# Sixteen tokens of the dense expert part become gathered rows, and its second product is turned round

### What does this kernel compute?

```python
sc = jnp.einsum('thjd,hjnd->thjn', q, sub_keys)          # tb=128 tokens, 8 heads, 2 halves, 128 keys
s_half, i_half = lax.top_k(sc, K)                        # K = 16
cand = s_half[:, :, 0, :, None] + s_half[:, :, 1, None, :]
cand_idx = i_half[:, :, 0, :, None] * N_KEYS + i_half[:, :, 1, None, :]
top_s, top_pos = lax.top_k(cand.reshape(tb, 8, K * K), K)
idx = jnp.take_along_axis(cand_idx.reshape(tb, 8, K * K), top_pos, axis=-1)
g = jax.nn.softmax(top_s, axis=-1)
h = gelu(jnp.einsum('td,thkd->thk', xb, u[idx]))         # u, v: 16,384 x 1024, f32
out = jnp.einsum('thk,thkd->td', g * h, v[idx])
```

### Which lines change?

Sixteen of the dense tokens (XM, tokens 256 to 271) leave the dense products, whose moving side then has 240 columns in place of 256. They are computed by gathered rows: 8 slots of 16 tokens share a gather of 128 rows, so 16 gathers of u (mu) and 16 of v (mv) do it. Their indices and weights go through DRAM to be laid out anew; their sums over the 8 slots are made by a small product with a selection matrix, into the same banks as the dense result. The v product is turned round: the tile of v is the stationary side, the weights of 240 tokens are the moving side, the result lies by channel and is transposed back to tokens at the end. The order has eleven rows fewer in the first part of the u stage.

```diff
+XM = 16
+MG = P // XM
+TD = HT - XM
+NGRP = TD // NTOK
...
-    for q in range(LATE * UNIT + LAG):
+    for q in range(LATE * UNIT + 3 * XM + 12):
...
+        m = q - LATE * UNIT - 4
+        if 0 <= m < 2 * XM and m % 2 == 0:
+            s.append(("mu", m // 2))
+        if m == 2 * XM - 2:
+            s.append(("mH", 0))
+        if m == 2 * XM + 4:
+            s += [("mhg", 0), ("mw", 0)]
+        if 0 <= m - 2 * XM - 8 < XM:
+            s.append(("mv", m - 2 * XM - 8))
...
-            work += [item] + rows(4 - (n >= 13))
+            work += [item] + rows(3)
...
-    work += [first] + on("sel", 0) + rows(9) + on("oh", 0) + [second] + rows(3) + on("oh", 1) + [keys, columns]
+    work += [first] + on("sel", 0) + rows(6) + on("oh", 0) + [second] + rows(3) + on("oh", 1) + [keys, columns]
...
-        while w < len(work) and spent < 3.44 * (j + 1):
+        while w < len(work) and spent < 3.25 * (j + 1):
...
-                        last = nc.tensor.matmul(PS[(i + 2) % 4][:, 0:HT], ub[:, c, :], T8[:, 1, c, :],
+                        last = nc.tensor.matmul(PS[(i + 2) % 4][:, 0:TD], ub[:, c, :], T8[:, 1, c, XM:HT],
                                                 start=(c == 0), stop=(c == KC - 1))
...
-            def v_half(j, t, n):
-                return nc.tensor.matmul(PS[4 + 2 * t + n][:, :], HBUF[:, j, t * P:(t + 1) * P],
-                                        STREAM[j % NS][:, n * HALF:(n + 1) * HALF], start=(j == 0),
-                                        stop=(j == NKEY - 1), skip_group_check=True)
...
+            def v_chunk(j, c):
+                at = c % 2 * HT
+                return nc.tensor.matmul(PS[4 + c // 2][:, at + XM:at + HT], STREAM[j % NS][:, c * P:(c + 1) * P],
+                                        HBUF[:, j, :], start=(j == 0 and c % 2 == 0), stop=(j == NKEY - 1), skip_group_check=True)
...
+            for c in range(KC):
+                at = c % 2 * HT
+                nc.tensor.matmul(PS[4 + c // 2][:, at:at + XM], XMA[:, c * P:(c + 1) * P], COLS[:, V_SEL:V_SEL + XM],
+                                 start=False, stop=True, skip_group_check=True)
...
+                elif step in ("mu", "mv"):
...
+                    if step == "mu":
+                        stt(row, row, 1.0, YM[:, :], ALU.mult, ALU.mult, accum_out=MH[:, i:i + 1]).then_inc(used, 1)
+                    elif i == 0:
+                        ts(XMA[:, :], row, MHG[:, 0:1], None, ALU.mult).then_inc(used, 1)
+                    else:
+                        dve.wait_ge(used, ROWSEQ[("mv", i - 1)] + 1)
+                        stt(XMA[:, :], row, MHG[:, i:i + 1], XMA[:, :], ALU.mult, ALU.add).then_inc(used, 1)
```

More of the change, by code:

```diff
@@ L38 @@
 NTOK = 4
-NGRP = HT // NTOK
+XM = 16
+MG = P // XM
+TD = HT - XM
+NGRP = TD // NTOK
+LASTV = 3
+ROW_KINDS = "ru", "rv", "mu", "mv"
 FIRSTJ = 64
@@ L54 @@
 V_FFN = V_FIRST + TOPK
-NCOLP = V_FFN + KC
+V_SEL = V_FFN + KC
+NCOLP = V_SEL + XM
 COVER = (0, 2, 16), (2, 4, 8), (4, 8, 4), (8, 16, 2)
@@ L84, in row_stream @@
             s.append(("w", n - 1))
-        if q >= LAG:
+        if LAG <= q < LATE * UNIT + LAG:
             s.append(("rv", q - LAG))
+        m = q - LATE * UNIT - 4
[7 more added lines that the diff above has]
+            s.append(("mv", m - 2 * XM - 8))
         if n < LATE and k == UNIT - 1:
@@ L101, in work_order @@
     place = [0]
+    known = [LATE]
     def rows(m):
         out = []
-        while place[0] < len(stream) and (m or stream[place[0]][0] not in ("ru", "rv")):
+        while place[0] < len(stream) and (m or stream[place[0]][0] not in ROW_KINDS):
             item = stream[place[0]]
-            m -= item[0] in ("ru", "rv")
+            if item[0] == "ru" and item[1] >= known[0] * UNIT:
+                break
+            m -= item[0] in ROW_KINDS
             out.append(item)
@@ L110, in rows @@
         return out
-    place_of_row = lambda: sum(kind in ("ru", "rv") for kind, _ in stream[:place[0]])
     o = many("x", 0, 4) + on("dt", 0) + many("x", 4, 5) + on("dt", 1) + many("cv", 0, 1) + many("x", 5, 6)
@@ L195, in work_order @@
         for q, item in enumerate(many("r", 4 * (n // 2), 4 * (n // 2) + 4)):
-            work += [item] + rows(4 - (n >= 13))
+            work += [item] + rows(3)
             if (n, q) == (13, 1):
-                work += on("ws", 2)
+                work += on("ws", 2) + on("mi", 0)
         work += on("y", n) + rows(2) + on("yc", n) + rows(1)
@@ L211, in work_order @@
             w += 1
-    o += work[w:]
+    o += work[w:] + on("my", 0)
     g = 0
@@ L219, in work_order @@
             o += [("gm", n) for n in range(max(0, g - 3), g) if ("gm", n) not in o]
-        o += on("gl", j) + on("og", g)
-        g += 1
+        o += on("gl", j)
+        if k == 0:
+            o += on("my", 1)
+        if g < NGRP:
+            o += on("og", g)
+            g += 1
         if k == 2:
@@ L225, in work_order @@
         o += rows(1 + (k % 4 == 0))
-    o += on("gm", NGRP - 1) + on("gw", NKEY - 1)
+    o += [("gm", n) for n in range(NGRP) if ("gm", n) not in o] + on("gw", NKEY - 1)
     first, second, keys, columns = pick(LATE)
@@ L229, in work_order, with block_program @@
     for n in range(LATE + 1, NUNIT):
+        known[0] = n
         first, second, keys, columns = pick(n)
         o += rows(14) + [first] + rows(14) + [second] + rows(12) + [keys] + rows(6) + [columns] + rows(18)
-    o += rows(NSLOT * 2 * HB) + many("fin", 0, 2)
+    known[0] = NUNIT
+    o += rows(len(stream)) + many("fin", 0, 2)
     return o
-def block_program(nc, x, x_t, w_in, w_dt, w_out, w_q, keys_t, u, u_t, v, rows, ffn_w, cols, consts, out, away, x_kept):
+def block_program(nc, x, x_t, w_in, w_dt, w_out, w_q, keys_t, u, u_t, v, rows, ffn_w, cols, consts, out, away, x_kept, m_index, m_weight):
     ctx = ExitStack()
@@ L293, in block_program @@
         SCRJ = place[0] // HT
-        HBUF = BIG[:, :].rearrange("p (j t) -> p j t", t=HT)
+        HBUF = BIG[:, 0:NKEY * TD].rearrange("p (j t) -> p j t", t=TD)
         ISELS = SCR[:, 1152:1664].rearrange("p (b j k) -> p b j k", b=HB, j=2)
@@ L314, in block_program @@
         TOPV = SMALL[:, 32:64].rearrange("p (j k) -> p j k", j=2)
-        MX = sb("MX", [P, 2, 2])
         NMX = sb("NMX", [P, 2, 2])
@@ L331, in block_program @@
         KT3 = sb("KT3", [P, 4, HT])
+        YM = SCR[:, 0:DM]
+        XMA = YM
+        MB = SCR[0:XM, 1664:1792].bitcast(I32)
+        MIDX = sb("MIDX", [P, XM], I32)
+        MW, MH = sb("MW", [P, XM]), sb("MH", [P, XM])
+        MHG = SMALL[:, 24 - XM:24]
+        OT = T8[:, 1]
         SQ = KT3[:, :, :].rearrange("p (b a) n -> p b (a n)", b=2)
@@ L401, in block_program @@
         x_away, x_back, masked = sem("x_away"), sem("x_back"), sem("masked")
+        my_full, ym_done, mi_ready, m_away, m_in, mh_ready, mhg_done = (sem(n) for n in (
+            "my_full", "ym_done", "mi_ready", "m_away", "m_in", "mh_ready", "mhg_done"))
+        ot_done, ot_full = sem("ot_done"), sem("ot_full")
         dve_seq, lam_step, lam_act = sem("dve_seq"), sem("lam_step"), sem("lam_act")
@@ L410, in block_program @@
         SQUARES, RES = nth(("qs", "ks")), nth(("R0", "R1"))
-        ROWSEQ = nth(("ru", "rv"))
+        ROWSEQ = nth(ROW_KINDS)
         KW, JS, done = {}, {}, [0, 0]
@@ L428, in block_program @@
         POS = {s: i for i, s in enumerate(ORDER)}
-        rows_until = lambda step: sum(s[0] in ("ru", "rv") for s in ORDER[:POS[step]])
-        FIRST_V = rows_until(("gm", NGRP - 1))
+        rows_until = lambda step: sum(s[0] in ROW_KINDS for s in ORDER[:POS[step]])
+        FIRST_V = rows_until(("gw", NKEY - 1))
         def spaces():
@@ L441, in opened @@
                 return first_of[name] + at, first, guard, end
-            tile = lambda name, at: ("gl", min(FIRSTJ, (first_of[name] + at) // HT - 1))
+            tile = lambda name, at: ("gl", min(FIRSTJ, (first_of[name] + at) // TD - 1))
             early = [
@@ L450, in spaces @@
             return [[opened(*e, tile(e[1], e[2])) for e in early[m]]
-                    + [(m * DM, FIRST_V + 6 + 8 * (m + 1), (vd_full, (m + 1) * DM // HT), ("fin", 1))]
+                    + [(m * DM, FIRST_V + 6 + 8 * (m + 1), (vd_full, -(-(m + 1) * DM // TD)), ("fin", 1))]
                     for m in range(MORE)]
@@ L486, in block_program @@
                 if (RING + m, at) in LAST_IN:
-                    j = at // HT if at // HT < FIRSTJ else FIRSTJ
+                    j = at // TD
                     CLOSED[j] = max(CLOSED.get(j, 0), LAST_IN[(RING + m, at)])
@@ L593, in _ @@
                     sp.wait_ge(hd_full, j - NS + 1)
+                if j == 46:
+                    sp.wait_ge(mi_ready, 1)
+                    sp.dma_start(m_index, MB[:, :]).then_inc(m_away, 16)
+                    sp.dma_start(m_weight, G[0:XM, HB, :]).then_inc(m_away, 16)
+                if j == 48:
+                    sp.wait_ge(m_away, 32)
+                    sp.dma_start(MIDX[:, :], m_index.rearrange("t (g k) -> g t k", k=XM)).then_inc(m_in, 16)
```

(115 more changed lines are left out.)

2 lines of the change are left out of this document (1 added, 1 removed).

### Where does the old version spend its time?

How to read it: one execution, slowest core, us unless ns; L and a number is a source line. 1 busy time by engine, 2 the same in 40 slices (tenths; PEclk the granted TensorE clock), 3 DMA queues, 4 the chain that set the end, 5 groups by cost and what they waited for, 6 DMA issues and landing times.

```text
span 1388.6 us, 16311 instructions
## 1 busy us (share of the span) xinstructions
PE 1364.4 (98%) x5402; PEld 934.3 (67%) x5402; DVE 1082.4 (78%) x2469; ACT 440.1 (32%) x1219; POOL 647.5 (47%) x516
## 2 busy tenths in 40 slices
PE   7999999999999999999999999999999999999999
PEld 5656648566588888888899999995444444444443
DVE  4535445899899999999998899997977677766655
ACT  2533532444412111112787887881000000000000
POOL 0000000823855443433486756774777666645430
PEclk9999999999999999999999999999999999999999
DMA  8322234975999999988799999999999999999997
GB/s 330 137 108 97 117 143 175 375 291 204 412 412 403 399 336 376 324 316 305 289 409 409 405 399 392 382 390 380 363 410 409 409 409 409 410 409 409 410 409 301
DMA packets 121763, 467.69 MB, mean 337 GB/s; under 512 B 13776, under 2 KB 14160, under 8 KB 115152
## 3 DMA queue, kind: packets, MB, share of 16 engines
q0 software_dynamic: 73728, 268.47, 49.7%
q1 hardware_dynamic: 47664, 197.66, 36.7%
q10 hardware_dynamic: 288, 0.52, 0.1%
HBM read 462.67 MB, written 3.93 MB: 336 GB/s over the span
## 4 chain that ended last, share of the span: by engine, by line
PE 71%; DVE 22%; issue 4%; ACT 1%; DMA 0%; SPq 0%; DVEq 0%; ACTq 0%
PE BANKS L953 32%; PE BANKS L929 15%; PE BANKS L729 11%; DVE X L1623 5%; PE BANKS L721 5%; PE BANKS L948 4%; DVE BIG L1434 2%; DVE BIG L1426 2%; DVE UV L1618 1%; DVE BIG L1618 1%; DVE BIG L1428 1%; DVE SMALL L1431 1%; DVE BIG L1449 1%; DVE SMALL L1423 1%; PE BANKS L701 1%
## 5 line engine op out<-in xcount | busy, mean ns | idle before, releaser
L1665 POOL DMA_INDIRECT UV<-u,IDX x173 | 217.6, 1258 | 376.6 <-DVE IDX L1495 244.4
L1665 POOL DMA_INDIRECT UV<-v,IDX x178 | 232.0, 1303 | 161.3 <-DVE X L1623 107.7
L1623 DVE SCALAR_TENSOR_TENSOR X<-UV,HG,X 128x1024 f32<-128x1024 f32 x178 | 228.4, 1283 | 33.9 <-DMA UV<-v,IDX 31.6
L1618 DVE SCALAR_TENSOR_TENSOR UV<-UV,Y 128x1024 f32<-128x1024 f32 x173 | 210.0, 1222 | 34.5 <-DMA UV<-u,IDX 34.0
L929 PE MATMUL BANKS<-T 128*128 128x256 f32 x1024 | 229.1, 379 | 0.0
L953 PE MATMUL BANKS<-T,BIG 128*128 128x512 f32 x512 | 225.2, 593 | 0.0
L953 PE MATMUL BANKS<-Y,BIG 128*128 128x512 f32 x512 | 225.1, 592 | 0.0
L929 PE MATMUL BANKS<-T,Y 128*128 128x256 f32 x992 | 221.9, 379 | 0.0
L929 PEld LDWEIGHTS BANKS<-T 128*128 128x128 f32 x1024 | 192.3, 190 | 24.5
L929 PEld LDWEIGHTS BANKS<-T,Y 128*128 128x128 f32 x992 | 186.3, 190 | 23.8
L953 PEld LDWEIGHTS BANKS<-Y,BIG 128*128 128x128 f32 x512 | 97.5, 190 | 122.3 <-issue 122.3
(11 more groups left out here) (272 smaller groups left out, 1244.7 us busy)
## 6 DMA issues: line engine op xcount, KB each, us to landing
T<-u_t SPq DMA_DIRECT2D x64, 512.0 KB, 6.7
T<-v SPq DMA_DIRECT2D x64, 512.0 KB, 6.8
Y<-v SPq DMA_DIRECT2D x64, 512.0 KB, 6.8
Y<-u_t SPq DMA_DIRECT2D x62, 512.0 KB, 6.6
BIG<-w_in SPq DMA_DIRECT2D x23, 1024.0 KB, 7.0
BIG<-w_q SPq DMA_DIRECT2D x16, 1024.0 KB, 8.9
BIG<-w_out SPq DMA_DIRECT2D x8, 1024.0 KB, 6.9
UV<-v,IDX POOLq DMA_INDIRECT x178, 9.0
```

Of the source, the lines that this page charges most:

```text
L1618: stt(row, row, 1.0, Y[:, n // 4, :], ALU.mult, ALU.mult, accum_out=acc).then_inc(used, 1)
L1623: stt(xb, row, HG[:, n % 2, i % UNIT:i % UNIT + 1], xb, ALU.mult, ALU.add).then_inc(used, 1)
L1665: pool.indirect_dma_start(row_place(s), None, u if kind == "ru" else v, bass.IndirectOffsetOnAxis(IDX[:, b, c:c + 1], 0)).then_inc(row_in[ ...
```

### How long did it take before?

| | before |
|---|---|
| device time, median of 3 | 1391.71 us (1390.98 to 1391.97) |
| the profiled execution, its own time | 1390.36 us |
| its span in the trace | 1388.6 us |
| TensorE busy (matmul) | 1364.4 us, 98% |
| VectorE busy | 1082.4 us, 78% |
| ScalarE busy | 440.1 us, 32% |
| indirect DMA queue | 268.47 MB |
| direct DMA queue | 197.66 MB |
| the u stage's matmuls, first and last start | 442.7 and 944.6 us |

### What was predicted before the run?

VectorE bounds the first u part (to 658 us), then DMA bandwidth: 267 us to 925 us, 485 us to 1410 us, plus 7 to 9 us of final adds and stores, span near 1418 us; forecast 1421 us, range 1403 to 1434.

### Did it help?

The edit cost 2.7% of the run time.

The changed kernel takes 1428.74 us (median of 4 runs, 1427.91 to 1428.81) against 1391.35 us before in the same comparison: 37.4 us more, a ratio of 1.0267 with a 95% interval of 1.0249 to 1.0285. The span of its profiled execution is 1426.7 us (1388.6 us before).

What follows compares the result with a forecast made beforehand.

Steps and rivals of the forecast that it cites:

- rows are bound by DMA bandwidth everywhere behind the first part of the u stage: Gathered rows: VectorE bounds them in the first u part, DMA bandwidth at 409 GB/s afterwards; 32 new gathers cost 41 us.
- only that part has DMA slack: First u part: the DMA moves only 308 GB/s at 600 to 700 us, where VectorE is busy 97.5 of 100 us.
- TensorE gains about 55 us, less some 5 us of transposes: Both stages: 240 columns of 256 save 0.21 us per tile, about 55 us; TensorE is done earlier, its gain not seen.
- the first u part ends 14 us sooner: First u part: with eleven rows moved out, it ends about 14 us sooner, near 658 us.
- the second part is then set by the DMA, 267 us: Second u part: 144 rows beside 64 tiles, 109 MB, take about 267 us, set by DMA, to 925 us.
- the eleven rows moved out of the first part cost 14 us later: Behind the first u part: the eleven rows come later, 5.8 MB or 14 us more for the DMA.
- 248 rows left for the v stage: V stage: 248 rows left where 205 were before; 130 MB with 67 MB of v and 1 MB of X, 485 us.
- the last of them at 1410 us: End of the v stage: rows last to 1410 us, then 7 to 9 us of final adds and stores, span near 1418 us.

### Why the prediction held, and where its sum was off

The main cause: the sixteen tokens that leave the dense products take no byte from the dense tiles, and add 32 gathers of 0.524 MB to a DMA that is full. With the new rows left out and all else as changed, the kernel took 1385.78 us in place of 1428.74 us: the rows cost 43.0 us. From 680 to 1340 us the DMA moved 408 GB/s with the rows and without them, so their 16.8 MB could only be added in time, 41 us at 409 GB/s. That bytes alone do this is shown by copies. In a kernel whose 32 new gathers bring 512 bytes for each place in place of 4 KB, with VectorE's work on them narrowed, 14.7 MB of plain copies from DRAM to DRAM, which nothing waits for until the very end, cost 25.7 us (1405.31 to 1431.03 us). At 409 GB/s they would be 36 us; about 9 us of them went into a gap that the short gathers had left (363 GB/s from 900 to 1040 us, 388 with the copies). VectorE's work on the new rows is not the cause: made 64 times narrower, it left the time at 1429.07 us.

What the prediction said, step by step:

- It forecast 1421 us, some 30 us more than before; 1428.74 us were measured, 37.4 us more and inside its range of 1403 to 1434 us.
- It said that rows are bound by DMA bandwidth everywhere behind the first part of the u stage, and that only that part has DMA slack. In the changed kernel the DMA is indeed full there (408 GB/s from 680 to 1340 us). In the kernel before it was full from 700 to 760 and from 1000 to 1100 us, but between 780 and 1000 us it moved 385 GB/s, some 5 MB or 13 us short of 409. The changed kernel has no such slack left with the new rows or without them, so it did not soften their price.
- It said that TensorE gains about 55 us, less some 5 us of transposes, and that this is not seen. TensorE was busy 45.7 us less. One added product for each v tile, which held TensorE's last v products back by 26.7 us, left the time at 1428.45 us. At most 5.6 us of all that the change saves are seen, by which the kernel without the new rows beats the kernel before; what they are made of was not taken apart.
- It said that the first u part ends 14 us sooner. The first one-hot product came only 5.5 us sooner, at 663.8 us. With the eleven rows that had been moved out of this part put back, it came at 676.7 us, so the rows themselves are 12.9 us. But the change adds a wait. VectorE's last choice of slots in this part came 12.0 us sooner; before, the product started 3.5 us ahead of that choice, and now it starts 3.1 us behind it, since ScalarE's copies and TensorE's transposes for the sixteen tokens come first. This term was mis-sized by about 9 us.
- It said that the second part is then set by the DMA, 267 us. It took 259.3 us, with TensorE at 50 of 50 us in the windows from 680 to 930 us and the DMA at 405 to 409 GB/s. The DMA was full, but TensorE did not wait for it. This step failed in its reason. By luck its error and that of the step before nearly cancel, and the last u product came at 923.1 us against a forecast 925 us.
- It said that the eleven rows moved out of the first part cost 14 us later and save about as much there. Put back, they changed the time by 0.9 us, so the two do cancel.
- It counted 248 rows left for the v stage; the trace counts some 251. It had the last of them at 1410 us, and the DMA's rate indeed falls from 409 GB/s through 356 GB/s (1400 to 1410 us) to 112 GB/s. But the last use was at 1419.63 us. The sum took rows as bound by the DMA to the end. The last 32 rows of v need the last sums of u, and the ring that holds gathered rows was full of them when those sums were done (15 of the 32 gathers had been issued by 1376.57 us); from there they went at VectorE's 1.39 us each, where 0.524 MB at 409 GB/s are 1.28 us. This term of the tail, missing in the sum, is 10 us, more than the 7.7 us between forecast and measurement.

### What carries over to other kernels?

Where TensorE and the DMA end together, as here, both are limits: work moved from one to the other made the kernel slower by the price on the second, and the relief of the first was hardly seen. Before dense work is turned into gathers, ask what bytes leave; narrowing the moving side of a product takes none from the streamed matrix, while each gathered row adds its own. A stretch in which the DMA stands at its full rate, here 408 to 409 GB/s with the added rows and without them, prices added bytes at that rate: 41 us, within 2 us of the measured 43.0 us. The end of such a sum wants a look of its own: the last rows went at VectorE's pace and not at the DMA's.

### What did the runs show of the hardware?

Gathers of 512 bytes for each of 128 places in place of 4 KB rows gave only a part of their bandwidth to the rows behind them: the DMA fell to 363 GB/s from 408 over 140 us, and of the 36 us that 14.7 MB take at 409 GB/s about 24 us came back, with VectorE's full work on these rows (1403.92 us) and with little of it (1405.31 us).

TensorE's granted clock was 1.00 (2.4 GHz) in the windows of the v stage. It was 0.50 (1.2 GHz) from 1350 to 1376 us, when TensorE had no matmul, and again from 1400 us on, after the last transposes, which ended near 1386 us; over 1341 to 1400 us, with 8.83 us of work in 59 us, its mean was 0.60. The lower clock cost nothing here, as the last row was used 34 us after the last transposes.

Turning the v product round put a weight load of 190 ns before each matmul record of 240 columns, where one stood before each record of 512 columns. TensorE's loads are then busy 93.83 of 100 us and its matmuls still without a gap, 0.20 us per record (495 in 100 us).
